# Four more load buffers and one split buffer fewer for the streamed weights of a two-block model on eight cores

**Trace summary.** One profiled execution on the slowest core, in us unless ns is written; L12 is line 12 of the kernel. 1 busy time (PEld: TensorE's weight loads), 2 busy tenths in 40 slices (PEclk: granted clock), 3 DMA queues, 4 the chain that ended last, 5 costly groups with the idle time before them and its releaser, 6 DMA issues.

```text
span 735.2 us, 9754 instructions; the slowest of 8 cores (722.2 to 735.2 us)
## 1 busy us (share of the span) xinstructions
PE 659.0 (90%) x3425; PEld 484.2 (66%) x3425; DVE 472.2 (64%) x946; ACT 361.7 (49%) x630; POOL 28.9 (4%) x22
## 2 busy tenths in 40 slices
PE   0488899898989899999999999899987999899987
PEld 0377887687878787877788887788644556453432
DVE  2687681357665557545766549755699779854472
ACT  2775320352355445543133858443858677463341
POOL 0000020041000000000000221000000000000000
PEclk9988888687899999999999999999999999999999
DMA  8995853111010101010115546546588759989994
GB/s 248 343 337 212 229 172 103 70 57 58 2 58 1 57 2 58 1 58 2 57 58 211 191 143 211 172 185 235 211 287 277 265 177 328 335 326 342 337 337 179
DMA packets 22862, 127.38 MB, mean 173 GB/s; under 512 B 2944, under 2 KB 3200, under 8 KB 11168
## 3 DMA queue, kind: packets, MB, share of 16 engines
q1 hardware_dynamic: 18992, 115.56, 45.8%
q10 hardware_dynamic: 3536, 10.94, 4.4%
q0 software_dynamic: 288, 0.28, 0.1%
HBM read 123.36 MB, written 2.36 MB: 171 GB/s over the span
## 4 chain that ended last, share of the span: by engine, by line
PE 63%; DVE 18%; ACT 8%; issue 6%; DMA 4%; ACTq 0%; DVEq 0%; SPq 0%
PE pj L1205 37%; PE po L1452 5%; DMA raw<-in_weights 4%; DVE w_lo L916 4%; DVE a_lo L916 3%; PE pt L1407 2%; PE sc L1188 2%; PE pj L1188 2%; ACT w_hi L1497 2%; PE pt L1356 1%; PE sc L1294 1%; PE sc L1272 1%; PE po L1151 1%; PE sc L1291 1%; DVE arena L1872 1%
## 5 line engine op out<-in xcount | busy, mean ns | idle before, releaser
L1205 PE MATMUL pj<-w_hi,a_hi 128*128 128x512 f32 (+2 forms) x492 | 207.0, 421 | 6.4 <-DVE a_lo L1884 5.0
L1205 PE MATMUL pj<-w_hi,a_lo 128*128 128x512 f32 (+2 forms) x492 | 196.9, 400 | 0.0
L1205 PE MATMUL pj<-w_lo,a_hi 128*128 128x512 f32 (+2 forms) x492 | 196.2, 399 | 0.0
L916 DVE TENSOR_TENSOR w_lo<-raw,w_hi 128x1024 fp32r<-128x1024 f32 x70 | 84.6, 1239 | 59.9 <-ACT w_hi L1497 58.6
L1205 PEld LDWEIGHTS pj<-w_hi,a_hi 128*128 128x128 f32 (+1 forms) x492 | 94.4, 192 | 30.2 <-issue 7.5
L1205 PEld LDWEIGHTS pj<-w_hi,a_lo 128*128 128x128 f32 (+1 forms) x492 | 93.9, 191 | 23.6
L1205 PEld LDWEIGHTS pj<-w_lo,a_hi 128*128 128x128 f32 (+1 forms) x492 | 94.5, 192 | 17.2
L1497 ACT ACTIVATE w_hi<-raw 128x1024 fp32r<-128x1024 f32 x70 | 71.5, 1054 | 49.3 <-DMA raw<-in_weights 27.3
L1452 PE MATMUL po<-arena 128*128 128x64 f32 (+2 forms) x400 | 51.0, 271 | 10.0 <-DVE arena L2137 6.2
L1452 PEld LDWEIGHTS po<-arena 128*128 128x128 f32 (+1 forms) x400 | 46.9, 185 | 15.0 <-DVE arena L2137 10.1
L2061 DVE TENSOR_REDUCE nmax<-sc 128x1 f32<-128x512 f32 (+5 forms) x76 | 36.1, 503 | 27.9 <-PE sc L1300 24.8
(11 more groups left out here) (266 smaller groups left out, 902.2 us busy)
## 6 DMA issues: line engine op xcount, KB each, us to landing
raw<-in_weights SPq DMA_DIRECT2D x49, 1024.0 KB, 6.4
arena<-in_weights SPq DMA_DIRECT2D x48, 1024.0 KB, 11.5
arena<-in_ada_t SPq DMA_DIRECT2D x12, 1024.0 KB, 20.6
arena<-in_x ACTq DMA_DIRECT2D x4, 512.0 KB, 13.2
arena<-in_x ACTq DMA_DIRECT2D x1, 2048.0 KB, 10.8
x_rows<-arena ACTq DMA_DIRECT2D x4, 512.0 KB, 3.6
arena<-in_mem ACTq DMA_DIRECT2D x1, 1024.0 KB, 9.4
arena<-in_b_gate ACTq DMA_DIRECT2D x6, 136.0 KB
```

The source lines that it names most:

```text
L916: return V.tensor_tensor(lo[:, z].rearrange("p k n -> p (k n)"), raw_ring[pl.raw_slot[u]][:, half], hi[:, z].rearrange("p k n -> p (k n)") ...
L1205: mm = pe.matmul(dst, st[x], mv[y], start=b["first"] and i == 0 and z == 0, stop=b["last"] and i == last and z == 2)
```

**Starting point.**

- median of 3 runs: 736.04 us (734.26 to 742.45)
- the profiled execution: 737.07 us, span of its slowest core 735.2 us
- spans of the eight cores: 722.2 to 735.2 us
- granted TensorE clock, mean of each core: 0.947 to 0.986 (slowest core 0.948)
- busy, share of the span: TensorE 90%, VectorE 64%, ScalarE 49%, GpSimd 4%
- moved by DMA: 127.38 MB, mean 173 GB/s
- direct loads from HBM into `raw` / `arena`: 49 and 48 of 1,024 KB

**Task.**

```python
def first_block(x, c, ...):                       # SEQ 512, D_MODEL 1024
    mod = silu(c) @ w_ada + b_ada
    h = rmsnorm(x, g_pre) * (1 + scale) + shift
    proj = h @ w_in                               # retention and sparse attention read it
    ...
    return x + gate * rmsnorm(mixed @ w_out, g_post)

def second_block(x, mem, ...):
    h = rmsnorm_2(x, g_mix)
    proj = h @ w_in_2                             # conv, q, k, v, q_m, three gates
    ...
    merged = sum(sigmoid(g_i + b_i) * (y_i @ w_br_i) for i in (conv, moba, mem))
    x = x + merged @ w_o
    h2 = rmsnorm_2(x, g_ffn)                      # D_FF = 2816
    a, b = split(h2 @ w_up)
    a = causal_dwconv3(a, ffn_conv_w, ffn_conv_b)
    return x + (silu(a) * b) @ w_down
```

**Patch.** The kernel gets four more load buffers. Two come from a smaller descriptor memory for GpSimd's DMAs (`dynamic_dma_scratch_size` of 1024), which leaves room for two more buffers of 8 KB for each partition in `raw`. The other two (`late`) lie where the fifth split buffer of the own part was (`a_hi[:, 4:8]` and `a_lo[:, 4:8]`), so that the own part has four split buffers from its start. The first block goes round four load buffers and not two; the own part begins with eight and not four, and still gets the four later ones at the same units. In the own part a unit is now split up to three units ahead and not four. The load of the third unit no longer waits for the first unit's split.

```diff
--- before.py
+++ after.py
@@ -131,13 +131,17 @@
 FFN_GROUPS = [4, 4, 4, 4, 4, 2]
 
 
-LAST_FIFTH = 29
-
-SPLIT_AHEAD = 4
+SPLIT_AHEAD = 3
 
 NARROW_AHEAD, NARROW_UNIT = 2, 58
 
 HIDDEN_SLOTS = [9, 10, 11]
+
+LATE_SLOTS = [14, 15]
+
+FIRST_RING = [0, 1, 12, 13]
+
+DMA_SCRATCH = 1024
 
 EARLY_SLOTS = {4: 8, 5: 7}
 
@@ -568,9 +572,11 @@
     pl.direct = {b["u"] for b in pl.beats if b["name"] in ("H", "UB", "DN")}
     pl.nth_split = [sum(p not in pl.direct for p in range(u)) for u in range(nu)]
     h = pl.hidden_unit
-    pl.raw_slot = [u % 2 for u in range(h)] + HIDDEN_SLOTS + [(u - len(HIDDEN_SLOTS)) % 2
-                                                              for u in range(h + len(HIDDEN_SLOTS), o)]
-    ring = [2, 3, 1 - pl.raw_slot[-1], pl.raw_slot[-1]]
+    cycle = lambda n: FIRST_RING[n % len(FIRST_RING)]
+    pl.raw_slot = [cycle(u) for u in range(h)] + HIDDEN_SLOTS + [cycle(u - len(HIDDEN_SLOTS))
+                                                                 for u in range(h + len(HIDDEN_SLOTS), o)]
+    n = o - len(HIDDEN_SLOTS)
+    ring = [cycle(n), cycle(n + 1), 2, 3, *LATE_SLOTS, cycle(n + 2), cycle(n + 3)]
     for u in range(o, nu):
         if u - o in EARLY_SLOTS:
             pl.raw_slot.append(EARLY_SLOTS[u - o])
@@ -580,13 +586,11 @@
         ring = ring[1:] + ring[:1]
     pl.w_slot = [None if u in pl.direct else pl.nth_split[u] % 2 for u in range(o)]
     w = pl.w_slot[-1]
-    ring = [1 - w, 2, w, 3, 4]
+    ring = [1 - w, 2, w, 3]
     for u in range(o, nu):
         if u in pl.direct:
             pl.w_slot.append(None)
             continue
-        if ring[0] == 4 and u - o > LAST_FIFTH:
-            ring = ring[1:]
         pl.w_slot.append(ring[0])
         ring = ring[1:] + ring[:1]
     before = lambda slots: [max((p for p in range(u) if slots[p] == slots[u]), default=None)
@@ -669,11 +673,16 @@
 
 
 
-        raw = sb("raw", [P, 2, 2048])
+        raw = sb("raw", [P, 4, 2048])
         w_hi = sb("w_hi", [P, 2, 4, 512], F32R)
         w_lo = sb("w_lo", [P, 2, 4, 512], F32R)
+        hi_at = nc.sbuf_base
         a_hi = sb("a_hi", [P, 16, S], F32R)
+        lo_at = nc.sbuf_base
         a_lo = sb("a_lo", [P, 16, S], F32R)
+
+        late = [nc.alloc_sbuf_tensor_at(f"late{i}", [P, 2048], F32, offset=at + 4 * S * 4)
+                for i, at in enumerate((hi_at, lo_at))]
         arena = sb("arena", [P, 84 * 256])
         first = sb("first", [P, CST + 5 + sum(n for _, n in COLS)])
         cst = first[:, 0:CST]
@@ -778,13 +787,15 @@
 
         raw_ring += [halves(view(28, 48))[:, :, 20 * 256:], halves(view(16, 8)), halves(view(56, 8))]
         raw_ring += [halves(view(a, 8)) for a in (16, 24, 32)]
+        raw_ring += [halves(raw[:, 2]), halves(raw[:, 3])]
+        raw_ring += [halves(v[:]) for v in late]
 
 
         own_x2 = part(82, 0, 8 * OWN, "p (k t) -> p k t", t=OWN)
         own_act = part(68, 0, 8 * OWN, "p (s b t) -> p s b t", s=2, b=4)
         fold = part(76, 0, OWN)
-        hi_ring = [w_hi[:, 0], w_hi[:, 1], a_hi[:, 8:12], a_hi[:, 12:16], a_hi[:, 4:8]]
-        lo_ring = [w_lo[:, 0], w_lo[:, 1], a_lo[:, 8:12], a_lo[:, 12:16], a_lo[:, 4:8]]
+        hi_ring = [w_hi[:, 0], w_hi[:, 1], a_hi[:, 8:12], a_hi[:, 12:16]]
+        lo_ring = [w_lo[:, 0], w_lo[:, 1], a_lo[:, 8:12], a_lo[:, 12:16]]
         up_row = view(56, 8, "p (s n) -> p s n", s=4)
         abuf = part(64, 0, 4 * OWN_W, "p (b n) -> p b n", b=4)
         fcv = part(64, 4 * OWN_W, 4 * OWN, "p (b n) -> p b n", b=4)
@@ -848,7 +859,7 @@
         mask_ready = sem("mask_ready")
         lo_dve_ready = sem("lo_dve_ready")
         out_saved = sem("out_saved")
-        raw_in = [sem(f"raw_in{i}") for i in range(12)]
+        raw_in = [sem(f"raw_in{i}") for i in range(16)]
         x2_turned = sem("x2_turned")
         fold_ready = sem("fold_ready")
         low_sum_ready = sem("low_sum_ready")
@@ -1030,9 +1041,7 @@
                     load_ada(i)
                 sp.dma_start(raw[:, 1], t_in["weights"][1]).then_inc(raw_in[1], 16)
                 load_ada(8)
-                for half in range(2):
-                    wait_lo(sp, 0, half)
-                sp.dma_start(raw[:, 0], t_in["weights"][2]).then_inc(raw_in[0], 16)
+                sp.dma_start(raw[:, 2], t_in["weights"][2]).then_inc(raw_in[12], 16)
                 for i in range(9, 12):
                     load_ada(i)
                 for v, kv in enumerate("kv"):
@@ -1048,9 +1057,11 @@
                     elif p is not None:
                         for half in range(2):
                             wait_lo(sp, p, half)
-                    if r > 8:
+                    if r in HIDDEN_SLOTS:
 
                         sp.wait_ge(ada_used, r)
+                    elif r in LATE_SLOTS and p is None:
+                        wait_beat(sp, last_mem)
                     elif u - OU in EARLY_SLOTS:
 
                         sp.wait_ge(normed, count["norm"][norm_all])
@@ -2382,7 +2393,8 @@
     arrays["first"] = np.ascontiguousarray(np.concatenate([constants(), token_positions(a), columns(a)], axis=1))
     per_core = [dict(zip(("own", "own_token"), own_constants(core))) for core in range(CORES)]
 
-    nc = _bacc.Bacc("TRN2", target_bir_lowering=False, num_devices=CORES)
+    nc = _bacc.Bacc("TRN2", target_bir_lowering=False, num_devices=CORES,
+                     dynamic_dma_scratch_size=DMA_SCRATCH)
     t_in = {}
     named = {}
     for name, v in {**arrays, **per_core[0]}.items():
```

**Forecast.** It took TensorE to bound the kernel nearly everywhere, VectorE for a while in the own part, and loads only at the end. The sum was 736 - 3 + 1 - 0.5 = 733.5 us, range 727 to 740.

**Effect.** New time over old: 0.9868, so faster.

The kernel after takes 725.82 us (721.68 to 735.11, 4 runs), against 735.15 us for the kernel before in the same comparison (731.82 to 742.45). The ratio is 0.9868, with a 95% interval of 0.9819 to 0.9918. The forecast was 733.5 us, 727 to 740. Timed again the kernel after took 734.54 us and the ratio was 1.0005 (0.9967 to 1.0044). The two numbers differ for this reason: in 12 of the 13 executions of the second timing two to eight cores, in pairs, ran at a mean granted TensorE clock under 0.965 (0.938 to 0.961 in all but one of them) and took about 732 us, which the kernel before did in 7 of its 17. So the cores above 0.965 are compared too. There the kernel before has 726.9 us in the median (226 core spans, beside the first four experiments) and 726.5 us (118, in the second timing), the kernel after 719.1 us (30, first timing) and 719.0 us (54, second timing).

A forecast was written before the change was run, and what follows sets the result against it.

The forecast's parts named there:

- the first block brings 0 to 1 us: First block: earlier loads and the dropped wait of the third unit's load bring 0 to 1 us, counted as 0.5.
- The end: Up to 710 us, DMA full: loads running up to 12 us further ahead remove two TensorE waits, about 3 us won.
- VectorE's stretch: Own part, 550 to 570 and 610 to 630 us: one unit less split ahead, 2.5 us of VectorE work; 1 us lost.
- The way to the other side: VectorE's attention and normalising bursts: two or three each expose a split's 2.5 us, giving 742 us; slower by over 1%: 0.14.

The follow-up runs named there:

- the first four experiments: Against the kernel before: one load moved, 737.82 us; first block's four load buffers alone, 729.29; splits three ahead without new buffers, 736.63; own part's changes alone, 730.75.

**Why the prediction was wrong.**

**The outcome and its main cause.** The forecast was 733.5 us (727 to 740); measured were 725.82 us against 735.15, a ratio of 0.9868 (0.9819 to 0.9918), and in a second timing 734.54 us, a ratio of 1.0005. The gain has two causes, and for each there is a kernel that has it alone: one load in the first block, which the forecast had left out, and the further load buffers of the own part, of which two were enough. The load is this: the second NQ unit, which has to be split, shared a load buffer with the fourth H unit, which TensorE reads directly, so its load began only when the H units were done. ScalarE, whose order has this unit's split ahead of the hidden layer's activation, stood 4.67 us waiting for it on core 6, and TensorE idled 0.3 to 4.3 us behind that; on six of eight cores its clock then fell to half for 3.4 or 6.8 us, which costs 1.7 or 3.4 us more. From the end of the H units to the first RQ beats the kernel before took 30.6 to 39.0 us, 34.2 in the median, and the kernel after 29.0 us on every core. With that single load moved to a third buffer, and nothing else, the stretch also took 29.0 us on every core. That this load made the stall is shown. Its share of the whole is less sure. Between the two profiled executions 6.1 of 9.6 us are there by the end of this stretch, but two other kernels with the same stall took 30.7 and 31.5 us for it. By the spans of the cores with a mean clock above 0.965 the kernel after gains 7.5 to 7.8 us; the one moved load alone gained 2.7 us, the first block's four buffers alone 3.7, and the changes of the own part alone 6.1. So the first block is worth 1.8 to 3.7 us and the own part 4.1 to 6.1, by whether a part is added alone or to the other; the own part is worth more behind a first block that is faster, since its loads are late there without the buffers (211.3 us with the first block's buffers alone, 206.9 or 205.4 with all).

**The step that failed: the first block brings 0 to 1 us.** The argument was that up to about 510 us a split seldom waits for a load, so that more load buffers can change little there. The only stretch given for it lies at 510 to 530 us. The profile had the sign: on the slowest core ScalarE waited 26.9 us for `raw` loads before 140 us, in four waits, 7.15 us of it for this unit, and the loads' queue waited 24.9 us for the H units. TensorE's own wait was labelled "issue", with 3.15 us on that core, and wasn't followed back through ScalarE's order. In place of 0 to 1 us the runs showed 1.7 to 5.2 us in that stretch, and with the first block's four buffers alone 729.29 us and a ratio of 0.9958 (0.9921 to 0.9994), or 3.7 us by the core spans.

**The end: about 3 us from two waits of 0.97 and 2.14 us.** Mis-sized. The first wait is gone, but the second still stands at 1.84 us on all eight cores in both profiled executions of the kernel after, and neither shows a wait of ScalarE for a load in the last 70 us. So a late load made at most 0.3 us of it. The rest is VectorE's order: two groups of the feed-forward part's convolution steps, 0.98 and 1.78 us, stand ahead of the low part that TensorE needs. On the cores without a fall of the clock the last stretch went from 32.8 to 33.4 us before to 31.8 or 31.9 after, so the end brought 1 to 1.6 us. What the buffers do there is more than that in another way: a first block that is faster makes the loads the limit at the end. With the first block's buffers alone the last stretch took 36.6 us in the median, with three splits ahead and no new buffer 38.0 us, and with the own part's buffers 31.9 to 33.4 us.

**VectorE's stretch: 1 us lost by one split less in hand.** Wrong in sign. With splits three ahead fewer of them stand before the convolution's steps on VectorE, so TensorE's waits of 1.01 and 1.87 us for those vanished (2.7 us gained between 513 and 565 us), and 1.5 us were given back later, a net gain of 1.2 us. Yet the trade of the fifth split buffer for two more load buffers is worth nothing in the end: with the old splits, five split buffers and only two of the four new load buffers, the own part took 206.8 us, against 206.9 for the kernel after timed beside it.

**The way to the other side, 742 us** by exposed splits with nothing won at the end: the kernel with the splits three ahead and no new buffer went that way, to 736.63 us, with its last stretch at 38.0 us and a ratio of 1.0033 whose interval (0.9998 to 1.0068) still holds no change. With the new buffers of the own part that stretch is at 33.4 us.

**What stays open.** In the second timing, 734.54 us, the kernel's trace repeats its gains. Its cores with a mean clock above 0.965 took 719.0 us against 726.5 for the kernel before, 1.0% less, but in 12 of 13 executions at least two cores were under 0.965, against 7 of 17 for the kernel before, and such a core takes 10 to 15 us more. So the work is shorter by about 1%, and whether the slowest core shows it depends on that clock. That 734.54 us lies within the forecast of 727 to 740 is luck: this clock brought it there, not the forecast's terms. The two parts measured alone have 0.9958 and 0.9973, which makes 0.993. Why the first timing had such cores in one execution of 4 and the second in 12 of 13 isn't known.

**What to carry to other kernels.**

When a load buffer passes from a unit that TensorE reads directly to one that has to be split, the load waits for the whole of the first unit's matmuls; look for such a pair before adding buffers everywhere, since one moved load made the first block's stretch as short as four buffers did, 29.0 us. Follow a TensorE wait marked "issue" back through the order of the engine that feeds it: the wait for a load can stand on ScalarE, ahead of something unrelated. And a faster front isn't kept if the loads of the last part stay where they are; read the end again after every gain ahead of it: with the first block's buffers alone the own part took 211.3 us, 2.2 more than before. Last, a wait for the low part of a late unit can be VectorE's own order and not the load; 1.84 of 2.14 us stayed here with every load in time.

**What the runs showed of the hardware.**

A short idle time can cost twice. TensorE idled 1.88 us on core 6 of the kernel before, and the granted clock between 125 and 130 us was 0.66 behind it, with a part of it at half (1.2 of 2.4 GHz):

```profile
127.00:128.00 1.00, 1.00 (x4) 0.71 (x4) 0.94 (x4) 0.00 (x0) 0.00 (x0) 0.50 0.81 336
```

The stretch took 32.5 us there, 3.5 more than the 29.0 without the idle time: 1.9 for the idle time and 1.7 for the clock. The Trainium skill, "TensorE: Matmul & The Clock Gate", section "What's actually happening", has the idle array at 1.2 GHz, and the level in the trace agrees, though here TensorE had been at work again for 1.5 us when the clock fell. In the five profiled executions without this idle time no core had a fall of the clock there. With it the fall isn't certain: in the three kernels with the stall it came on 12 of 24 cores, on one after 1.45 us of idle time and not on another after 2.69 us.

The other low level is 0.81, and it came to two neighbouring cores at a time. In the first profile of the kernel before, the slowest core had it from 46 us on, up to 207 us with two falls to half in between:

```profile
110.00:120.00 10.00, 10.00 (x71) 6.26 (x69) 2.90 (x4) 0.00 (x0) 0.00 (x0) 0.81 0.00 0
```

Cores whose mean clock was under 0.965 took 10 to 15 us more than the others of the same kernel, median against median, without the seven executions that had cores near 0.81 in the mean. The same page, section "Seeing it yourself", tells of a peak-current limit at 13/16 of the clock for a whole die; the level agrees (0.8125), but here cores 4 and 5 had it while 6 and 7 of their die stood at 0.978 and 0.974, so the measurement is followed. Executions with at least two cores under 0.965 were 29 of 43 for the kernels without the stall of the first block and 20 of 69 for those with it. Both timings have the difference (11 of 20 against 13 of 52, and 17 of 19 against 7 of 17), but the first timing of the kernel after has it in 1 of 4. That the denser first block brings this on is a guess: the runs show that the two go together, not why.
